# Half of the weight units of a mixture-of-experts ring loaded through GpSimd's queue

### What is the reference?

```python
def hier_moe(h, w_r1, b_r1, w_r2, b_r2, w_gate, w_up, w_down):
    ...                       # gates: top-1 group of 4, top-2 of its 8 experts
    for g in range(N_EXPERT_GROUPS):
        a = jnp.einsum('td,edf->tef', hf, w_gate[g])
        u = jnp.einsum('td,edf->tef', hf, w_up[g])
        hid = (jax.nn.silu(a.astype(jnp.float32)) * u.astype(jnp.float32)
               * gates[:, g, :, None])
        y = y + jnp.einsum('tef,efd->td', hid.astype(h.dtype), w_down[g]).astype(jnp.float32)
    return y.astype(h.dtype).reshape(B, S, D)

def reference(x, p, ...):
        h = rms_norm(x, g_mix[i])
        z = jnp.dot(h, w_in[i])
        a = moba_attention(q, k, v, rel_bias)
        b = causal_pool_mixer(u, w_pool[i], pool_scale[i])
        x = x + jnp.dot(jnp.concatenate([a, b], axis=-1), w_out[i])
        x = x + hier_moe(rms_norm(x, g_ffn[i]), ...)
        gate = jax.nn.sigmoid(jnp.dot(rms_norm(x, g_ple[i]), w_ple_gate[i]).astype(jnp.float32))
        x = x + (jnp.dot(p[i], w_ple_proj[i]).astype(jnp.float32) * gate).astype(x.dtype)
    return rms_norm(x, g_final)
```

### What does the change do?

From the ninth unit of the ring on (position 14 of the count of all units), units at odd places are issued by GpSimd, those at even places by SyncE. The odd places get semaphores of their own for the units that GpSimd loads, and TensorE's waits follow. The two units of w_ple_gate at the end, and the passes that run only when an expert has over 32 tokens, stay with SyncE. The steps of GpSimd are written out, not a loop of the program, so their addresses are constants. GpSimd's load of the final gain's row stands between its units of the second quad's gate and up and those of its down.

```diff
+        odd_slot_in = [sem(f"odd_slot_in{s}") for s in range(RING)]
...
+        def load_step(queue, step, quad0, arrived, free, base, units=range(STEP_UNITS), stage="inner", parity=None):
+
+            for u in units:
+                q, i = divmod(u, QUAD_UNITS)
+                kind, part = divmod(i, 4)
+                position = ring_position(u, stage == "first")
+                if parity is not None and position % 2 != parity:
+                    continue
+
+                queue.wait_ge(free, step * STEP_UNITS + position - base + 1)
+                if comes_by_part(stage, q, kind):
+                    w = (w_gate, w_up, w_down)[kind]
+                    queue.dma_start(expert_unit(position % RING), w[quad0 + q, part]
+                                    ).then_inc(arrived[position % RING], 16)
+                else:
+                    w = (whole_gate, whole_up, whole_down)[kind]
+                    queue.dma_start(unit(position % RING), (w[quad0 + q, part] if isinstance(quad0, int) else w[bass.ds(quad0 + q, 1), part][0])
+                                    ).then_inc(arrived[position % RING], 16)
+
+        in_ring = [u for u in range(STEP_UNITS) if u not in EARLY]
+        by_sync = ring_position(in_ring[RING], True)
...
-            load_step(0, 0, slot_in, ring_free, 0, in_ring[RING:], "first")
+            load_step(sp, 0, 0, slot_in, ring_free, 0, in_ring[RING:], "first", parity=0)
             with sp.Fori(1, STEPS - 1) as step:
-                load_step(step, step * QUADS_PER_STEP, slot_in, ring_free, 0)
-            load_step(STEPS - 1, (STEPS - 1) * QUADS_PER_STEP, slot_in, ring_free, 0, stage="last")
+                load_step(sp, step, step * QUADS_PER_STEP, slot_in, ring_free, 0, parity=0)
+            load_step(sp, STEPS - 1, (STEPS - 1) * QUADS_PER_STEP, slot_in, ring_free, 0, stage="last", parity=0)
...
+            second_gate_and_up = [u for u in in_ring[RING:] if u < QUAD_UNITS + 8]
+            load_step(pool, 0, 0, odd_slot_in, ring_free, 0, second_gate_and_up, "first", parity=1)
             pool.wait_ge(main_s["scattered"], 2)
             pool.dma_start(g_final_row, a["g_final"].rearrange("(o n) -> o n", o=1)).then_inc(gain_row_in, 16)
+            load_step(pool, 0, 0, odd_slot_in, ring_free, 0, range(QUAD_UNITS + 8, STEP_UNITS), "first", parity=1)
+            for step in range(1, STEPS - 1):
+                load_step(pool, step, step * QUADS_PER_STEP, odd_slot_in, ring_free, 0, parity=1)
+            load_step(pool, STEPS - 1, (STEPS - 1) * QUADS_PER_STEP, odd_slot_in, ring_free, 0, stage="last", parity=1)
...
+                def wait_for_unit(position):
+
+                    slot, uses = position % RING, (position - base) // RING + 1
+                    if arrived is slot_in and slot % 2 and (position >= by_sync or not first_quad):
+                        pe.wait_ge(odd_slot_in[slot], step * (16 * STEP_USES) + 16 * (uses - (by_sync - slot + RING - 1) // RING))
+                    else:
+                        pe.wait_ge(arrived[slot], step * (16 * STEP_USES) + 16 * uses)
```

More of the change, by code:

```diff
@@ L322, in _ @@
                 sp.dma_start(unit(s).rearrange("p (c n) -> p c n", c=4), w_out[1 - i]).then_inc(slot_in[s], 16)
[L324 to L341, removed]
+            load_step(sp, 0, 0, slot_in, ring_free, 0, in_ring[:RING], "first")
             sp.wait_ge(squared, squares(1, 1) + 2)
@@ L363, in _ @@
                     with sp.Fori(0, STEPS) as step:
-                        load_step(again * STEPS + step, step * QUADS_PER_STEP, more_in, more_free, FIRST_EXPERT_UNIT)
+                        load_step(sp, again * STEPS + step, step * QUADS_PER_STEP, more_in, more_free, FIRST_EXPERT_UNIT)
                 sp.wait_ge(more_free, RING + (PASSES - 1) * EXPERT_UNITS)
@@ L1128, in unit_in @@
                     position = ring_position(u, first_quad)
-                    pe.wait_ge(arrived[position % RING],
-                               step * (16 * STEP_USES) + 16 * ((position - base) // RING + 1))
+                    wait_for_unit(position)
                     return [[expert_unit(position % RING)[:, e, lo:lo + 512] for lo in (0, 512)]
@@ L1282, in _ @@
                         at = gate_positions[c // 4]
-                        pe.wait_ge(slot_in[at % RING], 16 * (at // RING + 1))
+                        before = (by_sync - at % RING + RING - 1) // RING if at % 2 else at // RING
+                        pe.wait_ge(slot_in[at % RING], 16 * (before + 1))
                     last = pe.matmul(psum[:, bank, 0:hi - lo],
```

### Where does the old version spend its time?

One profiled execution on the slowest core, in us unless ns is written; L12 is line 12 of the kernel. 1 busy time (PEld: TensorE's weight loads), 2 busy tenths in 40 slices (PEclk: granted clock), 3 DMA queues, 4 the chain that ended last, 5 costly groups with the idle time before them and its releaser, 6 DMA issues.

```text
span 611.5 us, 6259 instructions
## 1 busy us (share of the span) xinstructions
PE 481.8 (79%) x2650; PEld 251.9 (41%) x2650; DVE 68.5 (11%) x195; ACT 84.9 (14%) x206; POOL 20.8 (3%) x38
## 2 busy tenths in 40 slices
PE   8999999999898478747766865786488549769895
PEld 7886555554262144214321521261135114314544
DVE  2002221340100000000000000000000000000233
ACT  5002133630000110001000100000000000000553
POOL 0107002000000000000000000000000000000000
PEclk9999999999998698679986888777889679879999
DMA  8996946648999999999999999999999999999301
GB/s 342 389 332 259 412 192 247 266 144 320 415 428 428 428 428 427 429 425 430 427 429 428 429 429 427 428 429 429 429 429 429 428 428 427 429 410 413 156 6 62
DMA packets 29209, 223.75 MB, mean 366 GB/s; under 512 B 4888, under 2 KB 5568, under 8 KB 18304
## 3 DMA queue, kind: packets, MB, share of 16 engines
q1 hardware_dynamic: 27616, 217.87, 85.7%
q0 software_dynamic: 1568, 5.52, 2.5%
HBM read 222.32 MB, written 1.06 MB: 365 GB/s over the span
## 4 chain that ended last, share of the span: by engine, by line
PE 50%; DMA 43%; SPq 2%; DVE 2%; issue 1%; ACT 1%; DVEq 0%; ACTq 0%
DMA ring<-in_w_up 17%; PE psum L1167 14%; DMA ring<-in_w_gate 14%; DMA ring<-in_w_down 12%; PE psum L933 7%; PE psum L1137 5%; PE psum L972 5%; PE psum L1284 5%; PE psum L1148 3%; PE psum L937 2%; SPq L337 2%; PE psum L914 2%; PE psum L1249 1%; PE psum L1072 1%; PE psum L904 1%
## 5 line engine op out<-in xcount | busy, mean ns | idle before, releaser
L1167 PE MATMUL psum<-ring,bias_area 128*32 128x512 f32 x1216 | 170.2, 714 | 104.5 <-DMA ring<-in_w_down 49.9
L1167 PEld LDWEIGHTS psum<-ring,bias_area 128*32 128x32 f32 x1216 | 44.5, 127 | 203.9 <-issue 202.5
L1148 PEld LDWEIGHTS psum<-pool_area,h_sb 128*128 128x128 f32 x256 | 62.6, 333 | 13.5 <-issue 12.7
L1148 PE MATMUL psum<-pool_area,h_sb 128*128 128x128 f32 x256 | 63.5, 404 | 0.2 <-DVE pool_area L815 0.2
L933 PE MATMUL psum<-hT,ring 128*128 128x256 f32 x192 | 42.0, 380 | 0.8 <-ACT hT L418 0.8
L933 PEld LDWEIGHTS psum<-hT,ring 128*128 128x128 f32 x192 | 36.3, 190 | 6.3 <-ACT hT L418 1.0
L1249 PE MATMUL psum<-qk_area,pool_area 128*128 128x512 f32 x64 | 29.4, 601 | 7.2 <-DVE qk_area L830 7.2
L1137 PE MATMUL psum<-ring,bias_area 128*32 128x512 f32 x272 | 31.8, 596 | 2.6 <-ACT bias_area L523 1.4
L972 PE MATMUL psum<-ring,hT 128*128 128x512 f32 x64 | 29.9, 603 | 0.0
L1284 PE MATMUL psum<-ring,bias_area 128*128 128x512 f32 (+1 forms) x80 | 27.7, 507 | 0.0
L914 PEld LDWEIGHTS psum<-hT 128*128 128x128 f32 x132 | 17.8, 208 | 15.3 <-issue 14.3
(11 more groups left out here) (169 smaller groups left out, 290.1 us busy)
## 6 DMA issues: line engine op xcount, KB each, us to landing
ring<-in_w_down SPq DMA_DIRECT2D x32, 2048.0 KB, 16.1
ring<-in_w_gate SPq DMA_DIRECT2D x31, 2048.0 KB, 19.5
ring<-in_w_up SPq DMA_DIRECT2D x30, 2048.0 KB, 18.9
ring<-in_w_in SPq DMA_DIRECT2D x3, 2048.0 KB, 17.7
ring<-in_w_out SPq DMA_DIRECT2D x2, 2048.0 KB, 10.1
ring<-in_w_ple_gate SPq DMA_DIRECT2D x2, 2048.0 KB, 18.2
ring<-in_w_in SPq DMA_DIRECT2D x2, 1024.0 KB, 7.2
x_sb<-in_x SPq DMA_DIRECT2D x2, 512.0 KB, 3.7
```

Source lines behind the costliest of these rows:

```text
L1148: last = pe.matmul(psum[:, 6 + half, P * (c % 4):P * (c % 4) + P], eighths(h_sb, t, c), select[:, t, :, :], start=(t == 0), stop=(t == 1))
L1167: last = pe.matmul(psum[SLOTS * e:SLOTS * e + SLOTS, bank, :], lhsT[:, SLOTS * e:SLOTS * e + SLOTS], slots[e][:, lo:lo + 512], start=start ...
```

### How fast was the old version?

| | |
|---|---|
| median of 3 runs | 614.08 us (613.3 to 614.97) |
| profiled execution, its own time | 613.33 us |
| its span | 611.5 us |
| TensorE matmul busy | 481.8 us (79%) |
| VectorE, ScalarE, GpSimd busy | 68.5, 84.9, 20.8 us |
| moved by SyncE's queue | 217.87 MB, 85.7% of 16 engines' span |
| moved by GpSimd's queue | 5.52 MB, 2.5% |
| chain that ended last, by engine | PE 50%, DMA 43% |

### What was predicted before the run?

The prediction took the kernel to be bound by its transfers (engines full at 427 GB/s), not by issuing. It added 3 us for a lower rate to 614.1 us, giving 617 us, 8 times in 10 between 611 and 626.

### Faster or slower?

Slower: a run takes 0.74% more time than it did.

The changed kernel took 618.27 us (median of 5 runs, 618.01 to 619.81), against 614.09 us for the kernel before: a ratio of 1.0074, 95% interval 1.0055 to 1.0093, so slower by 4.5 us (3.4 to 5.7). The profiled execution (618.23 us) had a span of 616.6 us, 5.1 us above the one of before (613.33 us).

What follows compares the result with a forecast made beforehand.

Steps and rivals of the forecast that it cites:

- Bound by transfers, issuing is no limit: From 200 to 250 us transfer engines are full at 427 GB/s; taking half the issues off SyncE removes nothing from the path.
- the term of 3 us: Over all 85 units, both queues together run slower (410 against 419 GB/s, 2.1%, 9 us); a third taken, 3 us.
- the term of zero to 10 us: Last w_up set, landing at 543.59 us, late behind SyncE's w_down parts: at most 10 us, about zero if queues share evenly.

### Why the time came out in the range, and which steps of the prediction missed

The forecast was 617 us, slower by 3 us, with a range of 611 to 626; 618.27 us was measured, slower by 4.5 us (3.4 to 5.7). Direction and size held, but the size by luck: the 3 us were put on a fall of the rate that the runs do not show in that size, and what was paid came from elsewhere. The main cause of the slowdown that the runs isolate is at the end: SyncE's queue went on to the 4 MB of w_ple_gate while GpSimd's queue still had a part of w_down that TensorE needed first. Putting w_ple_gate behind w_down in GpSimd's queue cut TensorE's wait from 2.43 to 0.62 us, 1.8 us, and the ratio from 1.0074 to 1.0040, which is 2.1 us of the 4.5.

**Bound by transfers, issuing is no limit.** Right in the main: the transfer engines stayed full at 428 GB/s between 250 and 500 us, as before, and freeing SyncE of half of its issues gave nothing back. It read one row wrongly, though without an effect on the sum: the 28.53 us of the last w_up are the time from issue to landing, and TensorE itself stood 5.87 us before that set.

**The rate falls with two queues (the term of 3 us).** This step failed. It took the rate of a stretch at 74 us, 410 GB/s with both queues against 419 with SyncE's alone at 62 us, as the price of two queues, and a third of it for the kernel. It also took the 421 GB/s from 102 to 106 us for GpSimd's queue alone. Both queues were at work there, half and half (packets, MB, share of the engines, in the kernel before):

```profile
q1 hardware_dynamic: 206, 0.84, 51.4%
q0 software_dynamic: 205, 0.84, 51.1%
```

So both queues together had given 421 GB/s, more than the one alone at 62 us. The length of the rows does not tell these stretches apart, as all three had rows of 4 KB. Between 154 and 166 us, with rows of 4 KB too, the three stretches of 4 us had 413, 409 and 407 GB/s with one queue and 411, 409 and 411 with two. At 250 to 500 us, with rows of 16 KB, both queues together moved 106.89 MB against 107.06 MB with one: 0.4 us in 250, not a third of 2.1%. From 250 to 540 us the four profiles with full-width units and both queues lost 0.12 to 0.34 MB against the kernel before, 0.3 to 0.8 us; the one with all units from the ninth on through GpSimd's queue lost none there. That kernel took 614.95 us, a ratio of 1.0006 (0.9997 to 1.0016), so GpSimd's queue is not the slower one.

**The order at the end (the term of zero to 10 us, taken as zero).** The right kind of cost at the wrong transfer. The prediction looked at whether the last set of w_up would be late behind w_down parts of the other queue. That set was 2.2 us later in the profile, about what the bytes missing by then explain (0.92 MB, 2.2 us). It did not look one transfer further, at w_ple_gate, issued at 555.51 us in SyncE's queue. Before, one queue put it behind all of w_down. After, it ran beside the part that GpSimd's queue still owed, and TensorE got that part at 568.4 us, where in the kernel before it went on at 563.4 us without a wait.

**What the prediction did not name: the start.** The kernel's transfer engines run dry at 146 us, just before the tenth unit of the ring may be issued, the first that the change moved to GpSimd. SyncE issued it at 145.77 us and its first packet started at 146.83; GpSimd issued it at 146.23 us, took 0.76 us for it, and the first packet started at 147.68. By 150 us the changed kernel had moved 0.35 MB less, which is 0.8 us. No run took this away by itself. The run with all units from the ninth on through GpSimd's queue lost 0.32 MB at the ninth unit (140 us) and 0.16 MB more by 150 us, and was 0.43 MB behind at 540 us; its time allows up to 1.0 us.

**And: long rows beside short rows.** The prediction held that the bytes would move in nearly the same order. From 160 to 175 us both queues sent about as many packets (543 and 515), but 174 of GpSimd's were rows of 16 KB and nearly all data of SyncE's were rows of 4 KB; 4.23 MB against 2.10 MB. SyncE's half of the first whole w_up set took 26.8 us to land against 16.8, and TensorE got the set at 196.3 us and not 189.5. Splitting the short-row units evenly over the queues brought it back to 190.9 us: with the packet counts, this shows the mechanism. Its price is less certain. In the profile of the changed kernel the places of the ring came free late and 0.45 MB, 1.1 us, were lost between 200 and 250 us. Two profiles of kernels that run the same instructions up to 555 us, with w_ple_gate held back or moved to the other queue, had the set at 195.8 and 196.2 us and lost 0.10 MB and nothing there; TensorE went through it in 9.32 and 8.67 us in place of 9.86, at a granted clock of 0.73 and 0.78 in place of 0.63 from 196 to 204 us. The even split gave 1.0 us by the ratios (1.0040 to 1.0024), within their intervals.

So of the 4.5 us: about 2 us at the end, shown by taking it away (1.8 us by TensorE's wait, 2.1 us by the ratios, whose intervals touch at 1.0055); about 0.8 us at the start, read from the bytes moved and not tested by itself; 0 to 1.1 us for the uneven rows; 0.3 to 0.8 us spread over the middle, of which no run shows the cause. These are sizes from single profiles beside a median, and they need not add up to the 4.5 exactly.

Holding w_ple_gate back until GpSimd's last part of w_down had landed also took the 2.43 us wait away, but the time was 619.39 us: TensorE then stood 3.08 us, and not 0.65, before the transposes that follow a branch, and the transposes took 3.68 us in place of 2.19, at a granted clock of 0.50 behind that stall. The packets of code came 3.9 us after the last product of the experts started, with w_ple_gate's 4 MB still moving, and 1.1 us in the kernel before and in the changed one. That one caused the other was not tested.

### What carries over to other kernels?

Here the transfers were the limit, and a second queue brought no bandwidth (428 GB/s with one and with two); it changed the order of arrival. Follow each queue by itself to its last transfer and ask what the other queue moves beside it, above all what comes after the last byte that is needed soon, and keep later loads behind it in the same queue. A wait that only holds the later load back can cost more than it saves: here it took 2.43 us away and the time was still 619.39 us. Where two queues are at work at the same time, see whether their rows are of the same length: here the one with the long rows ran ahead, though what that cost in time stayed between 0 and 1.1 us. And check which queues were at work in a stretch before you take its rate for that of one queue.

### What did the runs show of the hardware?

- Queues with 16 KB rows on both sides shared evenly: 53.45 and 53.36 MB in 250 us. With long against short rows the bytes went 2 to 1 at nearly equal packet counts.
- GpSimd's queue, with 188 MB in all, moved as fast as SyncE's, 428 GB/s in the middle of the kernel.
- Into empty transfer engines the first packet of a 2 MB unit started 1.06 us after SyncE began to issue it (145.77 to 146.83 us) and 1.45 us after GpSimd did (146.23 to 147.68 us).
- Loading each unit in two halves of 64 partitions, one by each queue and both in flight, gave 230 GB/s in place of 428 (a 16 KB packet 1.14 us in place of 0.615) and 887 to 915 us in place of 614.
- TensorE's granted clock was 0.50 from 580 to 582.5 us in the kernel in which it had just stood 3.08 us, and 1.00 in the changed kernel, where it had stood 0.65 us: the transposes took 3.68 us and 2.19 us.
